# Down-weight bias products moved into the seventh turn of the expert loop, 5 identity products behind the loop for 17, and 64x64 products dealt to four tiles of TensorE

### What is the reference?

```python
def expert_block(args):                      # first block, for each expert e
    e, tok, g = args
    xb = hf[tok]
    gu = xb @ w1[e] + b1[e]                  # 1024 -> 2048
    gate = jnp.minimum(gu[:, :D_FF], SWIGLU_LIMIT)
    up = jnp.clip(gu[:, D_FF:], -SWIGLU_LIMIT, SWIGLU_LIMIT)
    act = (up + 1.0) * gate * jax.nn.sigmoid(SWIGLU_ALPHA * gate)
    return (act @ w2[e] + b2[e]) * g[:, None]

def step(state, inp):                        # second block, for each token
    r_t, w_t, k_t, v_t, a_t, b_t = inp
    sa = jnp.einsum('bhvk,bhk->bhv', state, a_t)
    state = (state * w_t[:, :, None, :] + sa[..., None] * b_t[:, :, None, :]
             + v_t[..., None] * k_t[:, :, None, :])
    return state, jnp.einsum('bhvk,bhk->bhv', state, r_t)
```

### Which lines change?

Four edits:
1. The four bias products leave the first expert and become `down_biases()`, behind the first expert of turn 6 (the 25th of 32). The first scatter now starts the banks. Turn 6 is taken out of the hardware loop and written out.
2. `stay_busy(0, 17)` becomes `stay_busy(0, 5)`.
3. Products of 64x64 are dealt to all four quarters of the array: for sets of an odd pair of heads (`odd(n)`), either the output goes to the other half of the partitions (`turns`), or the operands are read there (`turned`), and the output goes to the next bank. `in_fours` takes the four products one after the other. What is written turned in one step is read turned in a later one; three kinds of product stay in two quarters (both flags 0).
4. The solve has 13 entries instead of 12: where before `F` was a sum on VectorE after each product, there are now factors with the identity added (`a2_eye`, `a4_eye`, ...), so 4 entries are evacuated twice. One entry is wide, with 128 columns (two before), and one of the 64-column entries stays in two quarters. The recurrence takes all heads at once (no `for g in range(2)`), and the product of `akT` with `v_tok` for the next chunk is made ahead.

```diff
-                    pe.wait_ge(s_b2_loaded, 32)
-                    for h in range(TH):
-                        for c in range(2):
-                            mm(PS[:, 4 + 2 * h + c, :], gT[0:N_EXP, 128 * h:128 * h + 128],
-                               b2_all[0:N_EXP, 512 * c:512 * c + 512], start=True, stop=True)
...
-            with pe.Fori(1, N_EXP // TURN - 1) as t:
+            with pe.Fori(1, N_EXP // TURN - 2) as t:
                 for u in range(TURN):
                     expert_products(t, u)
+            for u in range(TURN):
+                expert_products(N_EXP // TURN - 2, u)
+                if u == 0:
+                    down_biases()
...
-            stay_busy(0, 17)
+            stay_busy(0, 5)
...
+            def in_fours(sets):
+                for n in sets:
+                    if not odd(n):
+                        for m in (n, n + NCH):
+                            for p in (0, 1):
+                                yield m, p
+
+            def pair_product(out, sets, lhs, rhs, turned, turns):
+                for n, p in in_fours(sets):
+                    r = row_of(n, p, turned)
+                    t = mm(out(n, row_of(n, p, turns)), lhs(n, r), rhs(n, r), start=True, stop=True)
                 return t
...
-        SOLVE = [(b0, a0, [(a2, None)]), (a0, b0, [(b2, None)]), (b2, F_a2, [(F, F), (a4, None)]),
-                 (a2, b2, [(b4, None)]), (b4, F, [(F, F)]), (a4, b4, [(b8, None)]), (b8, F, [(F, F)]),
-                 (F, off_eye, [(m1, None), (ET, None)]), (offT, F, [(m1T, None)]),
-                 (m1, m1T, [(m2, None)]), (m1T, ET, [(t7, ET)]), (m2, t7, [(invT, t7)])]
+        SOLVE = [(b0, a0, 1, 0, [(a2, 0), (a2_eye, 1)]), (a0, b0, 1, 0, [(b2, 0)]),
+                 (b2, a2, 0, 1, [(a4, 0), (a4_eye, 1)]), (a2, b2, 0, 1, [(b4, 0)]),
+                 (a4, b4, 1, 0, [(b8_eye, 1)]), (a4_eye, b0_eye, 1, 0, [(w1T, 0)]),
+                 (b8_eye, a2_eye, 0, 0, [(w2, 0)]), (w1T, w2, 0, 1, [(F, 0)]),
+                 (F, off_eye, 1, 0, [(m1, 0), (ET, 0)]), (offT, F, 1, 0, [(m1T, 0), (m1T_eye, 1)]),
+                 (m1, m1T, 0, 1, [(m2_eye, 1)]), (m1T_eye, ET, 0, 1, [(t7, 0)]), (m2_eye, t7, 1, 0, [(invT, 0)])]
```

More of the change, by code:

```diff
@@ L1010, in _, with down_biases, expert_products @@
             over = []
-            def expert_products(t, u, first=False, last=False):
+            def down_biases():
+                pe.wait_ge(s_b2_loaded, 32)
+                for h in range(TH):
+                    for c in range(2):
+                        mm(PS[:, 4 + 2 * h + c, :], gT[0:N_EXP, 128 * h:128 * h + 128],
+                           b2_all[0:N_EXP, 512 * c:512 * c + 512], start=False, stop=True, skip_group_check=True)
+            def expert_products(t, u, first=False, last=False, second=False):
                 e = t * TURN + u
@@ new lines, in block_of, with y_of, by_pair, sets_of_chunk @@
+            def block_of(which, n, r):
+                at = 128 * which + L * (n // (2 * NCH))
+                return PS[r:r + HD, 4 + odd(n), at:at + L]
+            def y_of(n, r):
+                at = S * (n // (2 * NCH)) + L * (n % NCH)
+                return PS[r:r + HD, 6 + odd(n), at:at + L]
+            def by_pair(x):
+                return lambda n, r: x[r:r + HD, n // NCH, :]
+            def sets_of_chunk(c):
+                return [n for n in range(NSET) if n % NCH == c]
+            x_out, sa_out, s_out, x2_out = [lambda n, r, which=which: block_of(which, n, r) for which in range(4)]
@@ new lines, in _, with product @@
+            for c in range(NCH):
+                sets = sets_of_chunk(c)
+                def product(out, lhs, rhs, turned, turns, first=False, last=False):
+                    for n, p in in_fours(sets):
+                        r = row_of(n, p, turned)
+                        t = mm(out(n, row_of(n, p, turns)), lhs(n, r), rhs(n, r), start=first and n < 2 * NCH,
+                               stop=last and n >= 2 * NCH)
+                    return t
+                old = by_pair(state[c % 2])
+                if c:
+                    pe.wait_ge(s_rec_state, c)
+                    product(x2_out, of(aT), old, 0, 0, True, True).then_inc(s_rec_x, 1)
+                    part(P_PA, 8 * c, 8 * c + 3, ya, 4)
+                    pe.wait_ge(s_y_psum, c)
+                    product(y_of, old, of(r_dec), 0, 0).then_inc(s_y_old, 1)
+                else:
+                    product(x_out, of(akT), of(v_tok), 1, 0, True, True).then_inc(s_rec_x, 1)
+                pe.wait_ge(s_rec_xe, c + 1)
+                product(sa_out, of(invT), by_pair(rec_rhs), 0, 1, True, True).then_inc(s_rec_sa, 1)
@@ L1387, in _ @@
-                t.then_inc(s_y_psum, 1)
+                    part(P_PA, 0, 5, ya, 4)
+                pe.wait_ge(s_rec_sae, c + 1)
+                if c < NCH - 1:
+                    sets = sets_of_chunk(c + 1)
+                    product(x_out, of(akT), of(v_tok), 1, 0, True, True).then_inc(s_rec_x, 1)
+                    sets = sets_of_chunk(c)
+                    product(s_out, of(b_tok), by_pair(rec_sa), 1, 0, True)
+                    product(s_out, of(k_tok), of(v_tok), 1, 0, False, True).then_inc(s_rec_s, 1)
@@ L1389, in _ @@
+                if c:
+                    pe.wait_ge(s_y_old, c)
+                product(y_of, by_pair(rec_sa), of(rbT), 1, 0, c == 0)
+                product(y_of, of(v_tok), of(rkT), 1, 0, False, c == NCH - 1).then_inc(s_y_psum, 1)
+                if c < NCH - 1:
+                    part(P_PA, 8 * c + (6 if c else 5), 8 * c + 8, ya, 4)
             pe.wait_ge(s_yT_evac, 1)
@@ L2403, in _ @@
                 v.tensor_tensor(half(rkT, hf), ps[:, 1], masked("up_incl"), ALU.mult).then_inc(s_sol_ready, 1)
-            for i, (x, y, res) in enumerate(SOLVE):
+            dve.wait_ge(s_mat_evac, 8)
+            for hf in range(2):
+                v.tensor_tensor(half(b0_eye, hf), half(b0, hf), masked("eye64"), ALU.add)
+            for i, (x, y, turned, turns, res) in enumerate(SOLVE):
                 for hf in range(2):
```

190 lines of the change are left out of this document (87 added, 103 removed).

### What does the profiler show before the change?

How to read it: one execution, slowest core, us unless ns; L and a number is a source line. 1 busy time by engine, 2 the same in 40 slices (tenths; PEclk the granted TensorE clock), 3 DMA queues, 4 the chain that set the end, 5 groups by cost and what they waited for, 6 DMA issues and landing times.

```text
span 1515.0 us, 21088 instructions
## 1 busy us (share of the span) xinstructions
PE 1442.9 (95%) x9005; PEld 791.4 (52%) x9005; DVE 479.5 (32%) x737; ACT 385.8 (25%) x536; POOL 77.5 (5%) x76
## 2 busy tenths in 40 slices
PE   8999999999999999999999999999998999899997
PEld 8898973333333333333333333333333998888776
DVE  5475532112121121121112112111212577743465
ACT  6555531111111111111111111111113566311034
POOL 1320000000000000000000000000001000451000
PEclk9999999999999999999999999999999999999999
DMA  9545388999999999999999999999997454221332
GB/s 357 168 140 153 119 345 326 392 426 428 428 427 427 429 429 428 428 429 429 428 429 428 429 428 429 428 429 427 428 428 265 159 174 140 95 75 58 114 115 106
DMA packets 52527, 481.75 MB, mean 318 GB/s; under 512 B 4784, under 2 KB 10416, under 8 KB 27760
## 3 DMA queue, kind: packets, MB, share of 16 engines
q1 hardware_dynamic: 50400, 474.76, 76.7%
q0 software_dynamic: 1168, 4.48, 1.1%
q10 hardware_dynamic: 896, 1.57, 0.3%
HBM read 479.22 MB, written 1.57 MB: 317 GB/s over the span
## 4 chain that ended last, share of the span: by engine, by line
PE 68%; DMA 23%; DVE 4%; ACT 3%; issue 1%; POOL 0%; SPq 0%; ACTq 0%; DVEq 0%
DMA ring<-in_w_expert_in_dram 23%; PE PS L969 18%; PE PS L988 10%; PE PS L681 4%; PE PS L682 4%; PE PS L683 4%; PE PS L944 3%; PE PS L995 3%; PE PS L1267 3%; PE PS L687 2%; PE PS L689 2%; PE PS L688 2%; PE PS L1226 2%; PE PS L960 1%; PE PS L952 1%
## 5 line engine op out<-in xcount | busy, mean ns | idle before, releaser
L969 PE MATMUL PS<-ring,big 128*64 128x512 f32 x1536 | 341.6, 596 | 21.1 <-DMA ring<-in_w_expert_in_dram 20.6
L2141 DVE TENSOR_SCALAR big<-PS 128x512 f32<-128x512 f32 x32 | 22.1, 691 | 700.5 <-PE PS L969 700.5
L969 PEld LDWEIGHTS PS<-ring,big 128*64 128x64 f32 x1536 | 105.6, 137 | 254.8 <-issue 208.5
L988 PE MATMUL PS<-ring,big 128*64 128x512 f32 x768 | 170.1, 595 | 0.0
L1631 ACT ACTIVATE big<-big 128x512 f32<-128x512 f32 x32 | 20.1, 629 | 479.0 <-DVE big L2141 479.0
L969 PE MATMUL PS<-big 128*64 128x512 f32 x512 | 114.3, 596 | 6.7 <-DMA big<-in_w_expert_in_dram 6.3
L681 PE MATMUL PS<-uT_high,w_high 128*128 128x256 f32 x352 | 103.4, 294 | 5.5 <-POOL w_rest L1878 4.5
L988 PEld LDWEIGHTS PS<-ring,big 128*64 128x64 f32 x768 | 53.9, 137 | 98.8 <-issue 97.4
L1481 ACT ACTIVATE w_high<-ring 128x1024 fp32r<-128x1024 f32 x65 | 68.6, 1058 | 124.3 <-PE PS L683 101.9
L682 PE MATMUL PS<-uT_rest,w_high 128*128 128x256 f32 x352 | 99.9, 284 | 0.0
L683 PE MATMUL PS<-uT_high,w_rest 128*128 128x256 f32 x352 | 99.3, 282 | 0.0
(11 more groups left out here) (416 smaller groups left out, 2003.2 us busy)
## 6 DMA issues: line engine op xcount, KB each, us to landing
ring<-in_w_expert_in_dram SPq DMA_DIRECT2D x96, 2048.0 KB, 30.9
ring<-in_w_expert_out_dram SPq DMA_DIRECT2D x48, 2048.0 KB, 35.3
big<-in_w_expert_in_dram SPq DMA_DIRECT2D x32, 2048.0 KB, 31.0
ring<-in_w_in_dram SPq DMA_DIRECT2D x32, 1024.0 KB, 5.1
big<-in_w_expert_out_dram SPq DMA_DIRECT2D x16, 2048.0 KB, 35.3
ring<-in_w_mem_kv_dram SPq DMA_DIRECT2D x8, 1024.0 KB, 5.6
ring<-in_w_out_dram SPq DMA_DIRECT2D x8, 1024.0 KB, 5.1
ring<-in_w_mem_q_dram SPq DMA_DIRECT2D x4, 1024.0 KB, 5.7
```

The lines of the kernel that those rows point to most:

```text
L969: t = mm(PS[CAP * c:CAP * c + CAP, 2 + b, :], xT_e[:, 2 * (j % 2) + i, j // 2, :], w[:, i, D * b + 512 * c:D * b + 512 * c + 512], start=F ...
L988: t = mm(PS[CAP * c:CAP * c + CAP, 0, :], actT[:, i, n, :], w[:, i, 512 * c:512 * c + 512], start=n + i == 0, stop=n + i == 4)
```

### How fast was the old version?

| | us |
|---|---|
| median of 3 runs (lowest, highest) | 1516.2 (1515.4, 1518.02) |
| the profiled execution | 1516.81 |
| its span, first to last instruction | 1515.0 |
| TensorE busy in the span | 1442.9 (95%) |
| VectorE, ScalarE, GpSimd busy | 479.5, 385.8, 77.5 |
| DMA, read from memory | 479.22 MB, 317 GB/s over the span |

### Faster or slower?

Faster: a run takes 1.5% less time than it did.

The changed kernel takes 1493.99 us (median of 4 runs, 1492.3 to 1497.38) against 1517.11 us for the kernel before, run beside it (4 runs, 1515.4 to 1519.98): ratio 0.9848, 95% interval 0.9824 to 0.9873. Run again in experiment 7 it was 1495.52 against 1516.4, ratio 0.9863 (0.9849 to 0.9877). Faster, by 21 to 23 us; the prediction said 1494 us, from a sum of 22.7.

A forecast was written before the change was run, and what follows sets the result against it. Bounds: the weight stream's end in the loop, TensorE's queue behind it, TensorE from 1316 to 1427 us. Terms 3.3 + 2.5 + 5.4 + 8.9 + 2.6 = 22.7 off 1516.8 gave 1494 us; range 1489 to 1503.

The forecast's parts named there:

- Bias term: First expert: without bias products the weight stream's hole at 266 to 270 us closes; -3.3 us (bounds -2.5 and -4).
- Identity term: Behind the expert loop: twelve fewer identity products let the transposes start earlier; -2.5 us (bounds 0 and -4.5).
- Four quarters, the pace: 64x64 products on four quarters: time halved, records starting at 15 ns; narrow 0.61 us, wide 1.02, full 1.08.
- Rival A: 64x64 products: queue or load path sets some 25 ns for a record, so short ones gain little; 1502 us, chance 0.22.
- rival B: 64x64 products: those on the same rows wait for each other, load and stream; 1540 us, chance 0.05.
- Before the solve: Behind the b product: b, k and a0 save 0.93 us each, three wide products 0.87 each; -5.4 us.
- The solve: Solve: faster products save 11.1 us, less 0.4 for gate-tile groups and 1.8 waiting for GpSimd; -8.9 us.
- The recurrence: Recurrence: about -1.0 us for each later chunk, little for the first, which waits for ScalarE; -2.6 us.

The follow-up runs named there:

- experiment 7: The changed kernel run again with nothing altered, as base for other runs and for its own spread: 1495.52 us.
- experiment 1: The kernel before with only the bias products moved to the 25th expert: 1511.99 us, ratio to before 0.9971.
- experiment 2: The kernel before with only the identity products behind the branch cut from 17 to 5: 1513.21 us, ratio to before 0.9978.
- experiment 3: The kernel before with bias products moved and five identity products, without the four quarters: 1510.42 us, ratio to before 0.9957.
- experiment 4: The changed kernel with no identity products behind the branch instead of five: 1495.02 us, ratio to the kernel before 0.9863.
- experiment 6: The changed kernel with VectorE's two b0_eye sums moved ahead of the evacuations of akT and rkT: 1490.49 us, ratio to the kernel before 0.9836.

### Why was the prediction right, point by point?

**What bounds the kernel** held: in the loop the stream's end, behind it TensorE's own queue, in the solve TensorE. It was seen in experiment 1, where 7 us more work in the 25th expert came out at the loop's end as nothing.

**Bias term, -3.3:** the mechanism is right, and in experiment 1 the size too. But the size hangs on the clock. The 1.7 us by which the gather was longer than in the second expert were a low clock behind the bias products, and "I take it that this goes with them" holds only where the clock falls there: in experiment 2 it doesn't, and the pair of experiments 2 and 3 gives 1.7 us instead of 3.3. In the profile after the term is +0.2 because the clock fell twice ahead of the first expert. The prediction took that stretch as unchanged and said nothing of its clock, which was 1.00 from 240 to 244 us in the profile of before.

**Identity term, -2.5:** with the first part in both kernels, the stage goes from 13.4 (experiment 1) to 10.9 (experiment 3), which is 2.5. That is one pair of profiles, and to meet the forecast with it is in part luck: with 17 products the stage took 16.0 and 13.4 us, with five or none 10.5 to 11.0 in seven profiles and 13.0 in one, so by the clock it is anything from 0.4 to 5.5; the runs of experiment 2 give 3.2 (1.8 to 4.9). Between the profiles of before and after it is 5.15, because that of before had the longer low stretch of the clock; the pause ahead of its last identity products, which I left in the term's bound of -4.5, went with it. The lower bound was 0.65 too near.

**Four quarters, the pace:** right. Rival A, no start under 25 ns for a record, and rival B, products on the same rows one behind the other, are both refuted by the narrow product of 0.69. The rule of the Trainium skill cited for A (TensorE: Matmul & The Clock Gate, Part 1: starts never closer than about 25 ns) does not hold across four tiles: here they come every 15 ns, and every 29 in the two quarters of before.

**Before the solve, -5.4:** -5.3 in experiment 7's profile and -3.9 in the first, which has the clock at 0.83, 0.50 and 0.82 in the three windows behind the b product's wait. A faster v product lengthened that wait from 1.06 to 2.02 us; I had counted the wait as harmless since VectorE releases it, which is true of the wait and not of the clock behind it.

**The solve, -8.9, is the step that failed:** "VectorE's two b0_eye sums come just while GpSimd works; should they be slowed, that lies ahead of the same GpSimd wait". They were slowed, from 0.65 to 2.75 us each, and what they hold up is not the rest part of tile 24 but VectorE's next evacuations, for which TensorE waits 2.03 us at 1338.06, and then runs at the low clock. The slowdown and the wait for GpSimd don't overlap fully: 6.8 came instead of 8.9, 7.5 where the clock stays full in the solve (48.70 us, experiment 4's kernel), and 8.3 with the sums moved (experiment 6). The last 0.6 of the 8.9 no run takes apart.

**The recurrence, -2.6:** it gave 3.6. A chunk takes 6.83 us, against 6.9 expected and 7.87 in the earlier trace rows:

```profile
1394.14 0.42 DVE L2490 TENSOR_TENSOR big<-PS,big 128x256 f32<-128x256 f32 x1 [0.90 <-PE PS L1406]
...
1400.97 0.42 DVE L2490 TENSOR_TENSOR big<-PS,big 128x256 f32<-128x256 f32 x1 [0.90 <-PE PS L1406]
```

So "about -1.0 for each of the later chunks" was right. It holds for the last chunk too, from its first sum or copy to the 128x2048 sum behind the recurrence: 7.61 us before (the first two lines), 6.48 after (from 1400.97 to the third).

```profile
1419.26 0.29 DVE L2418 COPY big<-PS 128x128 f32<-128x128 f32 x1 [1.19 <-PE PS L1355]
1426.87 2.28 DVE L2438 TENSOR_TENSOR big<-big,PS 128x2048 f32<-128x2048 f32 x1
...
1407.45 2.28 DVE L2509 TENSOR_TENSOR big<-big,PS 128x2048 f32<-128x2048 f32 x1
```

That is 1.04, 1.04 and 1.13 for the later three, and the first chunk gives 0.35 more (8.18 before, 7.83 after, from gate b's evacuation to the second chunk's first sum or copy). The term's 2.6 is less than the three together; that and the first chunk's 0.35 are the 1.0 us by which it was too small.

The mechanisms are thus right but for the one in the solve, and the stages measured apart give 3.3 + 2.5 + 5.3 + 6.8 + 3.6 = 21.5, where the measured difference is 21 to 23. That the median of four runs came out at 1494.0 is in part luck: the same kernel had 1495.5 when run again, and the profile of that, 21 us under the one of before, has next to nothing of the bias term (-0.4) and 5.15 us for the identity term instead of 2.5. What stays open is what decides whether the clock falls between 236 and 246 us, near 1290 us and 30 us before the end.

### What carries over to other kernels?

Products of 64x64 in fp32 that stand on two quarters of the array should be spread over all four even where two of them share rows: here they ran at twice the pace (a record every 15 ns instead of 29), down to 64 columns. Then look at what the faster engine waits for: a gap of 2 us ahead of a product can cost another 1.5 in low clock behind it (it did in the profile after and in experiment 6, not in those of experiments 4 and 7), and work moved into the gap pays for both. Keep VectorE's sums of two SBUF operands out of the time in which GpSimd works on SBUF, above all when an evacuation that TensorE needs is queued behind them.

### What did the hardware show that I had not expected?

VectorE's sum of two SBUF operands beside a working GpSimd took 2.75 us for 512 elements where 0.65 is normal, while its operations that read PSUM kept their 0.68 right behind it, with GpSimd still at work (the rows of experiment 6). GpSimd's first rest parts took 5.13 for two against 4.69 with the sums out of the way, and its next sum 2.80 against 2.37. The Trainium skill has this (SBUF — State Buffer, "SBUF: two separate sides": the port pair that VectorE and GpSimd share is an exclusive lock, taken by a VectorE operation with two SBUF inputs against a GpSimd operation that reads SBUF, and the other waits for the whole instruction). The trace agrees: the sum's extra 2.1 us is nearly one GpSimd rest part (2.35 alone, 2.57 here). Read before the prediction, it would have put the 5.50 us into the solve's term.

The same stands ahead of the b product. In the changed kernel GpSimd makes rest parts from 1302.23 us on, and VectorE's two operations on SBUF take 3.28 and 3.40 us, where one of the same size just ahead of them (L2414) takes 1.22; the sum that releases the b product (L2447) comes right behind them. Nobody moved these two, so that this would end the wait of 2.02 us is not shown.

```profile
1302.65 3.28 DVE L2415 SCALAR_TENSOR_TENSOR ring<-ring 128x1024 f32<-128x1024 f32 x1
1305.85 3.40 DVE L2417 TENSOR_TENSOR ring<-ring 128x1024 f32<-128x1024 f32 x1
```

The clock also fell while TensorE was busy: in experiment 1 the product with 32 rows (L1017, 4.09 us) ends in a stretch at 0.50 that lasts until about 962 us, and TensorE had waited for nothing since the 2.72 us for a load that ended at 935.64. The kernel before shows the same behind these products in the first expert (0.79, 0.50 and 0.86 from 258 to 264 us), and six of the eight profiles with the moved products do; experiments 3 and 7 don't, nor does experiment 2 in the first expert. What makes it fall there stays open.
